# Order of the S5 state products, and placing of VectorE's powers and norm products, in an eight-core hybrid trunk

## What was changed

In `pe_s5_y` the two full products of a block's middle pair are issued behind its four state products instead of ahead of them. In two chunks of the first layer (`c` 5 and 6) the powers of step 11 stand behind 22 down additions instead of 12. The 24 norm products are issued four a step over six steps (`norm`) or three a step over eight (`s5`), instead of five a step.

```diff
@@ pe_s5_y
         for q in range(nq):
             out = [self.bbank(self.bg[("y", h, b, m)])[:, q * NB:(q + 1) * NB] for m in range(2)]
-            for m in range(2):
-                T.matmul(out[m], self.kx[i][:, 2 * q + m, :], self.U[:, 2 * (q0 + q) + m, :], start=True, stop=False)
+            late = q == 1
+            if not late:
+                self.pe_s5_k(out, q0, q, i, True)
             for a, n in enumerate(("re", "im")):
                 for m in range(2):
                     r = slice(64 * m, 64 * m + 64)
-                    mm = T.matmul(out[m], self.mc[i][r, q, a, 16:144], self.hb[n][r, q, 1:1 + NB], start=False,
-                                  stop=(a == 1), tile_position=(64 * m, 0))
-                    if q == nq - 1 and a == 1:
+                    mm = T.matmul(out[m], self.mc[i][r, q, a, 16:144], self.hb[n][r, q, 1:1 + NB], start=(late and a == 0),
+                                  stop=(a == 1 and not late), tile_position=(64 * m, 0))
+                    if q == nq - 1 and a == 1 and not late:
                         mm.then_inc(self.pe_bg, 1)
+            if late:
+                mm = self.pe_s5_k(out, q0, q, i, False)
+                if q == nq - 1:
+                    mm[0].then_inc(self.pe_bg, 1)
+                    mm[1].then_inc(self.pe_bg, 1)
+
+    def pe_s5_k(self, out, q0, q, i, first):
+
+        T = self.nc.tensor
+        return [T.matmul(out[m], self.kx[i][:, 2 * q + m, :], self.U[:, 2 * (q0 + q) + m, :], start=first, stop=not first)
+                for m in range(2)]
@@ dve_slot
         if kind == "norm":
-            if 6 <= s < 11:
-                self.dve_norm(arg[0], arg[1], range(5 * (s - 6), min(24, 5 * (s - 5))))
+            if 6 <= s < 12:
+                self.dve_norm(arg[0], arg[1], range(4 * (s - 6), 4 * (s - 5)))
@@ dve_ffn
         for i, (m, n) in enumerate(DOWN):
-            if i == 12 and kind in ("s5", "prep"):
+            if i == (22 if (f, h) == (0, 0) and c in (5, 6) else 12) and kind in ("s5", "prep"):
                 self.dve_slot(kind, arg, s)
@@ dve_s5
-        if 6 <= s < 11:
-            self.dve_norm(1, h, range(5 * (s - 6), min(24, 5 * (s - 5))))
+        if 6 <= s < 14:
+            self.dve_norm(1, h, range(3 * (s - 6), 3 * (s - 5)))
```

## The computation

```python
def _ffn_half(x, g, w_gu, w_down):
    h = _rmsnorm(x, g)
    gate, up = jnp.split(h @ w_gu, 2, axis=-1)
    return (jax.nn.silu(gate) * up) @ w_down
...
for i in range(DEPTH):                       # DEPTH = 2, D_MODEL = 1024, D_FF = 4096
    x = x + 0.5 * _ffn_half(x, norm_g[i, 0], ffn_w_gate_up[i, 0], ffn_w_down[i, 0])
    h = _rmsnorm(x, norm_g[i, 1])
    if i % N_MIXERS == 0:                    # S5: h[t] = lb*h[t-1] + bb*u[t], y = Re(c*h) + d*u
        m, r, im = _s5_mixer(h, ...)         # 64 groups of 16 channels, 64 complex states each
    else:                                    # gated convolution over 3 positions
        m, b = _conv_mixer(h, buf[j], conv_w_in[j], conv_w[j], conv_w_out[j])
    x = x + m.astype(x.dtype)
    x = x + 0.5 * _ffn_half(x, norm_g[i, 2], ffn_w_gate_up[i, 1], ffn_w_down[i, 1])
y = _rmsnorm(x, final_norm_g)
```

## The kernel as it stood

| | |
|---|---|
| time, median of 3 runs | 3304.79 us (3304.2 to 3633.37) |
| profiled execution | 3304.16 us; span 3303.0 us |
| granted TensorE clock, all cores | 0.999 |
| PE / DVE / ACT / POOL busy | 99% / 56% / 22% / 13% |
| chain that ended last | PE 95%, DVE 2%, POOL 1%, DMA 1%, issue 1% |
| 16 gate and up matmuls of one step | 2.76 us (408 columns), 1.85 us (272) |
| 96 down matmuls of a chunk | 14.75 us |
| DVE L1427, addition to sb_x | 531 ns, x1536 |
| DVE L1391, norm product | 589 ns, x264 |

### Its profile

The page is one execution under the profiler, slowest core; times in us unless marked ns, Lnnn a source line. Parts: engine busy times, 40 slices in busy tenths (PEclk is TensorE's granted clock), DMA queues, the critical chain, the costliest instruction groups (busy, mean ns, idle before and its releaser), DMA issues.

```text
span 3303.0 us, 62718 instructions; the slowest of 8 cores (3300.1 to 3303.0 us)
## 1 busy us (share of the span) xinstructions
PE 3272.9 (99%) x21644; PEld 2079.5 (63%) x21644; DVE 1864.3 (56%) x4083; ACT 725.4 (22%) x1356; POOL 442.5 (13%) x523
## 2 busy tenths in 40 slices
PE   8999999999999999999999999999999999999998
PEld 6666666666666666666666666666666666666665
DVE  7777677766677666444454445444657444444445
ACT  3222313223222323111211112111221211131113
POOL 0001300002200022000200012000220200020000
PEclk9999999999999999999999999999999999999999
DMA  8754677664677643444344344444444443455443
GB/s 180 152 107 84 116 145 137 122 114 78 116 128 126 106 78 65 77 79 72 66 81 68 68 77 72 75 72 71 71 71 73 71 74 67 72 98 104 72 74 89
DMA packets 197024, 302.90 MB, mean 92 GB/s; under 512 B 97520, under 2 KB 134000, under 8 KB 196720
## 3 DMA queue, kind: packets, MB, share of 16 engines
q0 software_dynamic: 62640, 227.08, 42.6%
q1 hardware_dynamic: 132448, 69.58, 8.3%
q10 hardware_dynamic: 1632, 2.23, 0.3%
HBM read 497.92 MB, written 30.06 MB: 160 GB/s over the span
## 4 chain that ended last, share of the span: by engine, by line
PE 95%; DVE 2%; POOL 1%; DMA 1%; issue 1%; ACT 1%; SPq 0%; ACTq 0%; DVEq 0%; POOLq 0%
PE ps L798 63%; PE ps L884 27%; PE ps L1017 2%; DVE sb_xn L1391 1%; POOL sb_rstd L701 1%; DMA sb_x<-xT 1%; PE ps L972 0%; PE ps L854 0%; PE ps L968 0%; DMA sb_wlast<-wpc 0%; PE ps L950 0%; PE ps L787 0%; DVE sb_hid L1417 0%; ACT L1170 0%; DVE sb_x L1378 0%
## 5 line engine op out<-in xcount | busy, mean ns | idle before, releaser
L798 PE MATMUL ps<-sb_xn,sb_wbf 128*128 128x408 bf16 (+1 forms) x14208 | 2211.4, 317 | 0.5 <-DVE sb_ze L1667 0.5
L798 PEld LDWEIGHTS ps<-sb_xn,sb_wbf 128*128 128x128 bf16 x14208 | 1383.7, 98 | 791.2 <-issue 4.2
L1417 DVE TENSOR_TENSOR sb_hid<-ps,sb_tmp 128x408 bf16<-128x408 f32 (+1 forms) x768 | 409.5, 535 | 1142.5 <-PE ps L798 1011.8
L884 PE MATMUL ps<-sb_hid,sb_wbf 128*128 128x408 bf16 (+1 forms) x6048 | 941.5, 317 | 8.5 <-DVE sb_hid L1417 5.6
L1427 DVE SCALAR_TENSOR_TENSOR sb_x<-ps,sb_x 128x408 f32<-128x408 f32 (+1 forms) x1536 | 764.8, 531 | 136.6 <-PE ps L884 83.6
L1170 ACT ACTIVATE sb_tmp<-ps 128x408 f32<-128x408 f32 (+1 forms) x768 | 359.3, 472 | 2121.9 <-PE ps L798 2113.4
L884 PEld LDWEIGHTS ps<-sb_hid,sb_wbf 128*128 128x128 bf16 x6048 | 590.3, 98 | 349.2 <-issue 14.7
L683 POOL DMA_DIRECT2D sb_wbf<-wpc x430 | 230.4, 538 | 2748.2 <-PE ps L798 1897.1
L701 POOL TENSOR_TENSOR sb_rstd<-sb_rstd,sb_sq 128x1088 f32<-128x1088 f32 x72 | 179.9, 2498 | 50.7 <-ACT sb_sq L1098 44.1
L1391 DVE SCALAR_TENSOR_TENSOR sb_xn<-sb_x,sb_small,sb_rstd 128x408 bf16<-128x408 f32 (+1 forms) x264 | 143.6, 589 | 0.0
L1098 ACT ACTIVATE sb_sq<-sb_x 128x1088 f32<-128x1088 f32 x84 | 92.6, 1107 | 97.6 <-POOL sb_rstd L701 54.5
(11 more groups left out here) (179 smaller groups left out, 916.5 us busy)
## 6 DMA issues: line engine op xcount, KB each, us to landing
sb_wbf<-wpc POOLq DMA_DIRECT2D x430, 512.0 KB, 6.9
sb_cs<-w_cs SPq DMA_DIRECT2D x20, 408.0 KB, 6.4
sb_x<-xT SPq DMA_DIRECT2D x8, 544.0 KB, 14.3
w_xs<-sb_xn SPq DMA_DIRECT2D x16, 272.0 KB, 6.5
sb_U<-w_xs SPq DMA_DIRECT2D x128, 34.0 KB, 3.8
sb_xn<-w_ys SPq DMA_DIRECT2D x128, 34.0 KB, 6.0
yT<-sb_x SPq DMA_DIRECT2D x8, 544.0 KB, 9.0
sb_mc<-w_mc SPq DMA_DIRECT2D x20, 216.0 KB, 5.1
```

Source lines behind the costliest of these rows:

```text
L798: mm = T.matmul(self.bank(g)[:, 0:nsz], w[:, k, :], self.xn[:, h, k, n0:n0 + nsz], start=(k == 0), stop=(k == KT - 1))
L884: mm = T.matmul(self.bank(g)[:, 0:nsz], wv[kk // 2][:, kk % 2, m * 128:(m + 1) * 128], self.hid[:, kk, n0:n0 + nsz], start=(kk == 0), stop ...
L1417: V.tensor_tensor(self.hid[:, j, n0:n0 + nsz], self.bank(self.g[("up", f, c, h, j, n)])[:, 0:nsz], self.tmp[u % 4][:, 0:nsz], ALU.mult).th ...
```

## Measured

New time over old: 0.9965, so close to no change.

The changed kernel takes 3293.26 us (median of 7 runs) against 3304.79 before: a ratio of 0.9965 (95% interval 0.9954 to 0.9977), 11.5 us or 0.35% less, where 3293 was predicted.

What follows compares the result with a forecast made beforehand. The prediction took TensorE, busy 99% of the span, to bound the kernel; 4.4 + 2.6 + 2.8 + 2.2 = 12 us off 3304.8 gave 3293, between 3289 and 3299.

Steps and rivals of the forecast that it cites:

- The S5 order: In the S5 products, turning the middle pair removes two shape changes per block at 0.1 us, 22 blocks: 4.4 us.
- The powers: In the sixth chunk, longer gate and up groups after addition 22 absorb VectorE's delay, ending TensorE's sb_x wait: 2.6 us.
- Norm products in the S5 chunks: At the S5 chunk ends, three products a step remove both of TensorE's 1.4 us waits: 2.8 us.
- Norm products in the two last chunks: Four a step put 16 instead of 20 ahead of the deciding hidden product: 1.6 to 2.8 us, summed as 2.2.

## Review

### Why the prediction was right, and where its sum was not

The main cause of the 11.5 us: TensorE, busy for 99% of the span, changes between full products (128 rows) and half-height ones (64 rows) 44 times less, and no longer waits for VectorE at three places. By the stretches of the trace that is 4.6 us for the S5 order, 3.5 for the norm products spread over the two S5 chunks and 2.7 for the moved powers, 10.8 us together; the rest is within the scatter of the start (60.0 to 62.6 us to the first down product on the cores of the kernel before).

- **The S5 order.** The prediction counted two changes of shape fewer in each of 22 blocks at 0.1 us, 4.4 us; a block went from 1.34 to 1.13 us, 4.6 us in all. With the middle pair alone turned back the kernel took 3298.47 us instead of 3293.26. With the full products last in every pair, so that there were six changes a block as before, a chunk with two blocks took 48.16 us, as with them first (48.15) and against 47.73 with four: it is the number of changes, not the place of the full products. With the order alone put into the old kernel the time was 0.9985 of the old one. The Trainium skill's page "TensorEngine Tiling (Array Packing)", under Key Properties, says that changing the tiling mode drains TensorE; the trace fits that, with about 0.1 us lost at each change. That the loss is such a drain no run shows.
- **The powers.** 2.6 us were predicted and 2.73 came, but for another reason than stated. The prediction expected the powers to stay slow and the longer groups behind them to hide it. In fact they are no longer slow: six products took 4.6 us from 297.0 to 301.6 us beside four sums of GpSimd (290.47 to 300.93), and after the change they start at 301.3, when those sums have ended (299.2), and take 1.2 us. The collision was avoided, not absorbed, so the right number is in part luck. That the collision and not the place behind 12 additions cost the time is seen in the fifth chunk of the kernel before, where the six products stand at the same place with no sum beside them, take 0.28 us each, and TensorE waits for nothing. Nor is each product merely slower beside a sum: the two long ones (1.39 and 2.56 us) both end 0.15 us behind the end of a sum (298.40 after 298.25, 301.08 after 300.93), and the one between them, begun between two sums, took 0.28. By these rows a product is held until the running sum ends. The Trainium skill's "SBUF — State Buffer", under Who interferes with whom, has it that a VectorE instruction with two inputs from SBUF contends with a GpSimd instruction that reads SBUF; the trace agrees, with 2.56 us against 0.28 for the same product. No run had the powers late and still beside the sums, so whether the delay would also have been absorbed stays open.
- **Norm products in the S5 chunks.** Three a step let TensorE's wait for the last hidden products go in both chunks. The prediction took the longest wait, 1.4 us each, 2.8 in all; the stretch shortened by 1.77 us each, 3.5 in all, so this term of the sum was sized too small. The listed wait is only the idle time behind the ends that the profile gives the first four down matmuls (0.34 us each, while they start 0.17 us apart). By their starts the next ones came 2.24 us later (426.89 to 429.13), where four of 408 columns take 0.68 at 2.4 GHz: 1.56 us lost. Another 0.2 was lost just before the first product of the last piece (431.42). With this part and the powers undone both waits came back, and single cores took 3295.7 to 3298.6 us, where the old kernel took 3299.8 to 3303.4 on the same chip: only the order's 5 us were left.
- **Norm products in the two last chunks: the step that failed.** The prediction gave them 2.2 us: four a step leave about 2.1 us less work ahead of the hidden product that TensorE waits for, at the cost of up to 0.6 us a chunk of waiting for a bank. They gave nothing: with five a step put back there alone the kernel took 3293.65 us against 3293.26. The wait of 1.4 us for the hidden product does go, but TensorE then waits for a bank (1.05 us), for ScalarE (0.28 us) and for GpSimd's sums (0.85 us). The step took the removed wait for a gain and did not follow what stands behind it. All 24 products still stand ahead of VectorE's first addition, so ScalarE's first square, which needs the additions of the first row and the end of the norm products, comes no earlier (6.7 us behind the first down product either way), GpSimd's chain of 2.6 us a sum starts from it, and TensorE's norm matmul at the end of that chain comes 27.5 us behind the first down product either way. With the last four products put behind 12 additions that square came 3.5 us later and the kernel took 3302.37 us.

That the total came out so close, 3293.26 us where 3293 was predicted, is luck: 2.2 us too much for the last chunks partly cancelled against 1 us too little for the other three parts, and the 0.7 us still missing is of the size of the start's scatter, which is not shown to be its cause.

### What to carry to other kernels

A wait that is removed in front of a later wait of the same engine is worth only what the later one leaves: follow the second wait back to what releases it before counting the first, and list everything that this release itself waits for, the readers of the buffers that it overwrites among them. Where TensorE is the bound, order small products so that those of one shape stand together (4.6 us here). Work of VectorE with two SBUF inputs, such as the powers here, is best placed by GpSimd's timeline, not by VectorE's own load.

### What was not expected of the hardware

The price of a change between full and half-height products was about the same in either direction: about 0.1 us, 0.21 us for the two that a block of 1.34 us lost, whether the full products stand first or last. And a product of 128 x 128 f32 on VectorE stretched ninefold, 0.28 to 2.56 us, beside a sum of GpSimd of 2.5 us, and ended 0.15 us behind that sum; the next one ran at its usual 0.28 us at once.
